# Issuing the attention products item by item instead of two heads at a time

**Profiler page.** How to read it: one execution, slowest core, us unless ns; L and a number is a source line. 1 busy time by engine, 2 the same in 40 slices (tenths; PEclk the granted TensorE clock), 3 DMA queues, 4 the chain that set the end, 5 groups by cost and what they waited for, 6 DMA issues and landing times.

```text
span 1583.9 us, 20745 instructions
## 1 busy us (share of the span) xinstructions
PE 1491.8 (94%) x6895; PEld 1033.9 (65%) x6895; DVE 1248.6 (79%) x1161; ACT 1000.3 (63%) x806; POOL 229.6 (14%) x232
## 2 busy tenths in 40 slices
PE   6999999995899999999999999999999999999992
PEld 5865654453577777777777777777777777777760
DVE  4343553218799999999999999999999999999977
ACT  4334344214577777777777777777777777777751
POOL 2002222000211111112111111111211111111200
PEclk9999999996899999999999999999999999999995
DMA  6201002516699999999999999999999999999917
GB/s 228 97 10 43 12 1 107 193 68 230 253 365 369 362 368 366 357 365 371 361 372 369 372 359 363 365 356 365 363 364 371 370 361 367 368 358 365 369 56 286
DMA packets 91080, 453.18 MB, mean 286 GB/s; under 512 B 11296, under 2 KB 11328, under 8 KB 57200
## 3 DMA queue, kind: packets, MB, share of 16 engines
q1 hardware_dynamic: 83552, 436.07, 72.8%
q0 software_dynamic: 7504, 16.79, 3.1%
HBM read 444.83 MB, written 17.56 MB: 292 GB/s over the span
## 4 chain that ended last, share of the span: by engine, by line
PE 78%; DVE 3%; ACT 1%; issue 0%; DMA 0%; POOL 0%; DVEq 0%; ACTq 0%; POOLq 0%
PE bank L658 67%; PE bank L621 3%; PE bank L652 3%; PE bank L671 2%; DVE res L1350 1%; DVE low L1272 1%; PE bank L742 1%; PE bank L610 0%; PE bank L525 0%; PE bank L646 0%; DMA misc<-ffn_rows,tok_idx 0%; PE bank L551 0%; DVE ring L1357 0%; ACT parts L877 0%; PE bank L600 0%
## 5 line engine op out<-in xcount | busy, mean ns | idle before, releaser
L658 PE MATMUL bank<-parts 128*96 128x512 f32 x3072 | 992.7, 398 | 8.2 <-DVE low L1272 6.1
L1272 DVE TENSOR_TENSOR low<-ring,parts 128x2048 fp32r<-128x2048 f32 x384 | 870.7, 2288 | 68.4 <-ACT parts L877 66.6
L877 ACT ACTIVATE parts<-ring 128x2048 fp32r<-128x2048 f32 x384 | 737.8, 1924 | 279.1 <-PE bank L658 279.1
L658 PEld LDWEIGHTS bank<-parts 128*96 128x96 f32 x3072 | 498.7, 162 | 219.7 <-DVE low L1272 9.0
L658 PE MATMUL bank<-low,parts 128*96 128x512 f32 x1536 | 608.1, 396 | 0.0
L658 PEld LDWEIGHTS bank<-low,parts 128*96 128x96 f32 x1536 | 249.9, 163 | 102.5 <-issue 0.5
L1447 POOL DMA_INDIRECT misc<-ffn_rows,tok_idx x32 | 80.1, 2504 | 961.4 <-DVE tok_idx L1208 961.4
L514 PE MATMUL bank<-parts 128*128 128x512 f32 (+4 forms) x888 | 152.8, 332 | 5.5 <-DVE parts L979 2.8
L514 PEld LDWEIGHTS bank<-parts 128*128 128x128 f32 (+1 forms) x888 | 130.3, 193 | 30.9 <-DVE parts L979 7.2
L979 DVE TENSOR_TENSOR parts<-ring,parts 128x512 fp32r<-128x512 f32 x40 | 29.5, 737 | 70.8 <-ACT parts L759 70.8
L881 ACT ACTIVATE parts<-bank 128x768 fp32r<-128x768 f32 x65 | 51.7, 795 | 29.5 <-PE bank L652 29.5
(11 more groups left out here) (197 smaller groups left out, 807.6 us busy)
## 6 DMA issues: line engine op xcount, KB each, us to landing
ring<-in_w_gu_dram SPq DMA_DIRECT2D x256, 1024.0 KB, 5.9
ring<-in_w_down_dram SPq DMA_DIRECT2D x128, 1024.0 KB, 5.6
ring<-in_w_in_dram SPq DMA_DIRECT2D x6, 2048.0 KB, 9.3
ring<-choice_rows SPq DMA_DIRECT2D x8, 1024.0 KB, 11.9
ring<-in_w_out_dram SPq DMA_DIRECT2D x1, 4096.0 KB, 12.8
res<-in_x_dram SPq DMA_DIRECT2D x4, 512.0 KB, 5.3
ffn_rows<-ring SPq DMA_DIRECT2D x4, 512.0 KB, 2.8
out_dram<-ring SPq DMA_DIRECT2D x4, 512.0 KB, 2.7
```

The lines of the kernel that those rows point to most:

```text
L658: mm = pe.matmul(out_bank[0:SLOTS, :], lhs[:, x_half, k, :], w[:, q * 512:(q + 1) * 512], start=(start and n == 0), stop=(stop and n == 2))
L877: act.activation(stage[:, g % STAGES, :, :], src, ACT.Copy).then_inc(hi_done, step_of(it, g))
L1272: v.tensor_tensor(dst, src, stage[:, g % STAGES, :, :].bitcast(F32), ALU.subtract).then_inc(lo_done, step_of(it, g))
```

**Old kernel.**

| | before |
|---|---|
| median of 3 runs | 1585.45 us (1585.32 to 1586.05) |
| profiled execution, time | 1586.05 us |
| profiled execution, span | 1583.9 us |
| TensorE busy | 1491.8 us, 94% |
| VectorE busy | 1248.6 us, 79% |
| ScalarE busy | 1000.3 us, 63% |
| GpSimd busy | 229.6 us, 14% |
| mean granted TensorE clock | 0.974 |
| attention stage, first scores to last product | about 103 to 276 us |

**Task.**

```python
z = einsum('bhqd,bhkd->bhqk', q, k) * scale
log_keep = where(valid, -softplus(z), 0.0)          # valid: key before query
later = cumsum(log_keep, axis=3, reverse=True) - log_keep
w = where(valid, exp(log_sigmoid(z) + later), 0.0)
out = einsum('bhqk,bhkd->bhqd', w, v)
```

**Change tried.** TensorE's queue is written with one item in each step of its loop. Before, a step of two items issues `scores` of two items, a projection unit, `log_weights` of two items, a second unit, and `attend` of two items. After, a step issues `scores(s)`, `log_weights(s-2)`, the unit of step s if there is one, and `attend(s-4)`. The instructions, their operands and their waits are the same, and the loops of the other engines are untouched.

```diff
-            for s in range(0, NI + 4, 2):
-                if s < NI:
-                    scores(s)
-                    scores(s + 1)
-                if s in unit_at:
-                    project(unit_at[s])
-                if 2 <= s < NI + 2:
-                    log_weights(s - 2)
-                    log_weights(s - 1)
-                if s + 1 in unit_at:
-                    project(unit_at[s + 1])
-                if s == NI + 2:
-                    for n in range(len(jobs) - 2, len(jobs)):
-                        evac_wait(pe, n)
-                    width_norm(0)
-                if s >= 4:
-                    attend(s - 4)
-                    attend(s - 3)
+            for s in range(NI + 4):
+                if s < NI:
...
+                    if s >= LB:
+                        pe.wait_ge(w_done, s - LB + 1)
+                    pe.matmul(banks[s % LB][0:keys, 0:T - t0], kT[r:r + HD, h // 2, k0:k0 + keys],
+                              qT[r:r + HD, h // 2, t0:T], start=True, stop=True).then_inc(z_done, 1)
+                if 2 <= s < NI + 2:
+                    i = s - 2
...
+                    if b >= 0:
+                        pe.wait_ge(masked, masks_before[i + 1])
+                    else:
+                        pe.wait_ge(sp_done, i + 1)
...
+                    if b != 3:
+                        t1 = P * (b + 1)
+                        pe.wait_ge(later_done, masks_before[i - 1])
...
+                    mm.then_inc(logw_done, 1)
                 if s in unit_at:
                     project(unit_at[s])
...
+                if s == NI + 3:
                     for n in range(len(jobs) - 2, len(jobs)):
                         evac_wait(pe, n)
                     width_norm(0)
...
+                if 4 <= s < NI + 4:
+                    i = s - 4
...
+                    if b >= 0:
+                        pe.wait_ge(w_masked, masks_before[i + 1])
+                    else:
+                        pe.wait_ge(w_done, i + 1)
+                    if b == 3 and h % 2 == 0 and h >= 4:
+                        pe.wait_ge(att_copied, h // 2 - 1)
+                    pe.matmul(banks[OB + (h // 2) % 2][r:r + HD, t0:T], vN[0:keys, b + 1, HD * h:HD * (h + 1)],
+                              wT[i % NW][0:keys, 0:T - t0], start=(b == 3), stop=True,
+                              skip_group_check=True).then_inc(av_done, 1)
```

More of the change, by code:

```diff
@@ L532, in _ @@
             pe.wait_ge(masks_ready, 3)
[L533 to L556, removed]
-                                   start=False, stop=True, skip_group_check=True)
-                mm.then_inc(logw_done, 1)
@@ L560, in attend @@
[L560 to L572, removed]
@@ L574, in _ @@
-            for s in range(0, NI + 4, 2):
-                if s < NI:
-                    scores(s)
-                    scores(s + 1)
+            for s in range(NI + 4):
+                if s < NI:
+                    h, b = att_items[s]
+                    t0, keys = span(b)
+                    k0 = META + t0 if b >= 0 else 0
+                    r = HD * (h % 2)
+                    if s >= LB:
[4 more added lines that the diff above has]
+                    i = s - 2
+                    h, b = att_items[i]
+                    t0, keys = span(b)
+                    L = banks[i % LB]
+                    if b >= 0:
+                        pe.wait_ge(masked, masks_before[i + 1])
+                    else:
+                        pe.wait_ge(sp_done, i + 1)
+                    mm = pe.matmul(L[0:keys, 0:T - t0], neg_tri[0:keys, 0:keys], sp[i % NSP][0:keys, 0:T - t0],
+                                   start=False, stop=True, skip_group_check=True)
+                    if b != 3:
+                        t1 = P * (b + 1)
+                        pe.wait_ge(later_done, masks_before[i - 1])
+                        mm = pe.matmul(L[0:keys, t1 - t0:T - t0], neg_one[:, 0:keys], later[h % 2][:, t1:T],
+                                       start=False, stop=True, skip_group_check=True)
+                    mm.then_inc(logw_done, 1)
```

**Predicted.** TensorE was taken to set the pace of the attention stage. Lost overlap 9 + 3 us, stalls 10.6, less 5 for avoided waits, made 17.6, plus 1.5 for operand shape changes: 1604.5 us, range 1594 to 1613.

**Outcome.** The edit cost 2.7% of the run time.

| | before | after |
|---|---|---|
| median | 1585.38 us (1582.58 to 1586.05, 4 runs) | 1626.43 us (1620.08 to 1629.87, 4 runs) |
| profiled execution, time | 1586.05 us | 1627.7 us |
| profiled execution, span | 1583.9 us | 1625.5 us |
| mean granted TensorE clock | 0.974 | 0.959 |
| first `scores` to last pair of `attend` | 103.4 to 279.0 us | 100.7 to 319.9 us |

The ratio is 1.0268 (95% interval 1.0238 to 1.03): 41 us slower. The stretch from the first `scores` to the last `attend` grew from 175.6 to 219.2 us in the traces, by about as much as the whole; the rest of the program only moved.

What follows compares the result with a forecast made beforehand.

Steps and rivals of the forecast that it cites:

- The direction, and where it is decided: Attention stage: TensorE sets the pace and its gain or loss moves the end one for one; slower, chance 0.88.
- The stalls: Before `attend`, waiting for GpSimd's mask: ten stalls of 1.45 to 1.8 us, about 16.5 us, 10.6 more than before.
- The lost overlap: `attend` products of a head pair no longer run together; fifteen of twenty pairs overlapped: about 9 us lost.
- The small terms: TensorE in the stage: 3 us lost `scores` overlap, 1.5 us operand shape changes, 5 us given back for waits.
- changes of operand shape: TensorE's queue in the single order: more changes of operand shape, estimated at 1.5 us.
- waits that the single order avoids: Second `scores` waits less for ScalarE, projections less for VectorE: 5 us given back.
- The way to the other side: Even feed of other engines removes nearly all TensorE's 12 us idle, mask in time: 1581 us; faster, chance 0.07.

Runs made afterwards that it cites:

- both repairs: Single order with `attend` of two items together at every second step and GpSimd masking item s-2 before adding item s: 1582.74 us, ratio 0.9988.

**Why the prediction was wrong.**

**The direction, and where it is decided, were right.** It said that TensorE sets the pace of the attention stage and that its time there passes to the end one for one. The stage grew by 43.6 us from first `scores` to last `attend` in the traces, from a start 2.7 us earlier, and the span by 41.6 us.

**The size was wrong: forecast 1604.5 us with a top of 1613, measured 1626.4.** The forecast summed 19.1 us where 41.0 came.

**The stalls were counted rightly, but taken at their idle time only; this is the step that failed.** The prediction foresaw ten stalls before `attend`, 16.5 us, against 5.9 us before, and entered the difference, 10.6 us. The trace has ten, 16.2 us against 5.6. GpSimd adds item s-2 before it masks item s-4, the addition waits for `log_weights(s-2)`, and where no projection stands between `log_weights` and `attend`, TensorE waits for both. What was missing is that TensorE's granted clock falls as well: in the window from 280 to 320 us it averaged 0.74, while the kernel before had 1.00 in every 20 us from 120 us to the end of the stage, and a matmul that takes 1.03 us at 2.4 GHz took 1.88 us at 1.2 GHz. With only GpSimd's two operations exchanged, so that the mask no longer waits, the single order took 1597.6 instead of 1626.4 us. That is the main cause of the outcome: 28.8 of the 41 us are the stalls and what they bring with them, 16.2 us as idle time and 12.6 us beyond it. The same exchange in the order of pairs gave 5.0 us, so where the forecast had 10.6 us more for stalls, the runs have 28.8 - 5.0 = 23.8. In the two profiled executions, 32.5 us apart, the same matmul groups of the stage are busy longer with the stalls: projections 83.3 against 79.0 us, `attend` 35.1 against 32.6, `scores` 35.3 against 33.6, the two matmuls of `log_weights` 39.3 against 34.5 and 27.4 against 22.8. These sum to 17.9 us, and the idle time before these groups is 15.0 us longer. The two sums together, 32.9 us, account for the distance. The profiled execution with the stalls (1627.7 us) is above the median of its kernel and the one without them (1595.2 us) is the fastest of its kernel. Some 1.1 of the 17.9 us lie in the first projection unit (5.51 against 4.43 us), which stands behind a wait of 2.7 us that both kernels have, and are not the mask's doing.

Another cause was open: that the clock falls because the `attend` products run alone. With the mask first they all still ran alone, and the clock was 1.00 in all but one 20 us window from 120 to 280 us. So lone products do not bring it by themselves. They do raise the number of stalls: with `attend` back in pairs and the mask last, the single order had five, 5.1 us, and took 1593.0 us.

The Trainium skill, "TensorE: Matmul & The Clock Gate", section "A second HAM failure mode: psum-queue depth-cycling", tells of a bf16 kernel in which short idle moments of TensorE between groups of matmuls, coming often enough, make the clock move to and fro between its two levels. The trace agrees in that no single idle time between the first `scores` and the last `attend` was over 2.2 us, and the clock fell and rose several times. Which stall is followed by a fall is not fixed, though: 2.16 us of idle time at 141.7 us was, the same 2.16 us at 190.5 us was not, and 1.28 us at 221.0 us was.

**The lost overlap was the right mechanism with too small a size.** The prediction gave about 9 us for `attend` products of two heads no longer running side by side. The group was busy 19.8 us before, when fifteen of twenty pairs overlapped, and 32.6 us in the single order with the mask put first, at the same 489 ns for a record: 12.8 us. An `attend` alone takes as long as two together (0.86 against 0.87 us at 384 columns, 1.07 against 1.08 at 512), so a pair that is separated costs a full product more, and the forecast's 0.4 to 0.9 us was low for the widths that it spoke of. In the time of the whole kernel, with the mask already put first, putting `attend` back in pairs took it from 1597.6 to 1582.7 us, by the ratios 14.1 us; there all twenty pairs overlap (16.5 us, so 16.1 us less for the group). One short fall of the clock, at 254 us, was gone as well in the second trace; what it had to do with the order of `attend` stays open, since a third run, with `attend` in pairs and the mask last, had it too, at 251 us. The Trainium skill, "TensorEngine Tiling (Array Packing)", section "Key Properties", says that tiles of the array work independently of one another, and the 0.86 us for one and 0.87 us for two agree.

**The small terms nearly cancelled.** The prediction gave 3 us for `scores`, 1.5 for changes of operand shape, and took 5 back for waits that the single order avoids. With the mask first and `attend` in pairs in both orders, putting `scores` and `log_weights` of single items in turn gave 1582.7 us against 1580.5 (ratios 0.9988 and 0.9974, intervals that overlap): 2.2 us, not clear of noise, against the forecast's -0.5. The groups of `scores` and `log_weights` did grow, `scores` from 29.2 to 33.8 us and the first matmul of `log_weights` from 30.9 to 34.0; against that, `attend` fell by 1.8 and TensorE's idle time before the groups of the stage by 3.7. One premise of the 5 us was wrong: it had a pair of 256-column `scores` need 0.7 to 0.9 us where it took 1.50, but that is the time of two that overlap. Issued singly they take 0.70 each, 1.40 for two, so 0.1 us is gained there.

**The way to the other side did not come.** It said that an even feed would take nearly all of TensorE's idle time away. The waits for VectorE did shrink, from 4.0 to 0.7 us, but the mask did not arrive in time.

Put together, from the order of pairs to the single order: taking the stalls of the mask out of the order of pairs takes off 5.0 us, single `scores` and `log_weights` add 2.2, single `attend` adds 14.9 by the medians, and the stalls with the clock add 28.8; 40.9 in sum, of 41.0 measured. The steps follow one another from kernel to kernel, so that the sum comes out is no further proof; what they show is the size of each. What stays open is the share of the 12.6 us that belongs to each stall: no run changed one stall alone. One fall of the clock in the single order has no idle time near it, at 271 us with the stalls and at 254 us with the mask first; it stands behind a run of narrow matmuls (16 keys), was there with `attend` in pairs and the mask last (251 us), and was not in the trace with both repairs. What brings it was not tried.

**What to carry to other kernels.**

A queue that issues small products in pairs may look like untidy unrolling and still do two jobs: it puts products on different halves of the array side by side, and it lets one wait on another engine serve two items. Before changing such an order, follow each wait back through the other engine's own loop: here GpSimd's mask, which leaves no wait when it is put first, stood behind an addition that needed the very instruction TensorE had just issued, and exchanging the two took 5.0 us off the kernel before and 28.8 us off the changed one. And where a forecast adds idle gaps to TensorE, their length is not yet their price: 5.6 us of gaps, none over 1.1 us, cost 5.0 us in the order of pairs, and 16.2 us of gaps, of 1.2 to 2.2 us, cost 28.8 us in the single order.

**What the hardware showed that was not expected.**

The times of the kernel after spread over 9.8 us in the four runs of the comparison (1620.08 to 1629.87) and over 16.1 us in all thirty that were timed (1620.08 to 1636.17, median 1628.3, so the stalls may cost some 2 us more than the 28.8); those of the kernel before over 5.8 us in fourteen (1581.86 to 1587.66). A clock that falls behind some stalls and not behind others would spread the times so, but the stalls are not all of it: with the mask first and `attend` in pairs no stall before `attend` is left, and ten runs still spread over 8.9 us (1579.55 to 1588.48). What moves those was not looked for.

And in the single order with `attend` back in pairs, 1.37 us of idle time ahead of 140.05 us was all that stood in 26 us before a fall, while in the kernel before, whose gaps from 104 us on were up to 1.25 us inside the stage, the clock stayed at 1.00 from 120 us to the end of the stage. A stall of 1.43 us in the kernel after, ahead of 126.4 us, had no fall behind it: these traces give no length of idle time that divides the two.
